# The final stage of a decoder step: cache keys turned by VectorE in 32x32 blocks, and scores as small products by row group and head strip

### Which function is being tuned?

```
DEC_BATCH, DEC_SEQ, PAST_LEN, PAGE_SIZE, HEAD_DIM = 8, 4, 4096, 128, 128     # 4 heads C, 4 heads D
# forgetting attention (C): 32 pages of 128 keys per sequence, through page_table
F = jnp.cumsum(jnp.concatenate([lfp.astype(F32), logf], axis=1), axis=1)
o_c = fox_attend(cq, F[:, P:], P + jnp.arange(L), jnp.concatenate([kp, ck], 1),
                 jnp.concatenate([vp, cv], 1), F, kpos)
#   s = einsum('bqhd,bkhd->bhqk', q, k) + Fq - Fk; softmax(s) @ v
# dilated windows (D): branches (128, 1), (512, 4), (2048, 16) over a buffer of 2,048 keys
parts = [gather_branch(dq, kcat, vcat, q_loc, slopes, dil, win // dil) for win, dil in D_BRANCHES]
o_d = merge_branches(parts).astype(x.dtype)
o = jnp.concatenate([o_c.reshape(b, L, W_C) * jax.nn.silu(cg), o_d.reshape(b, L, W_D) * jax.nn.silu(dg)], -1)
y = x + o @ w_out          # prompt and sample
```

### What was edited?

Keys are no longer turned by TensorE. VectorE transposes the whole 128x512 key tile of an item from SBUF to SBUF, which turns each 32x32 block in place in its own row group: a row group of 32 partitions then holds, for its 32 keys, the channels of a head in four blocks. A score is the sum over four channel blocks j; the product of a row group, a head strip and a block has a contraction of 32 rows, 32 weights and up to 256 columns (8 items of 32 keys). So a group of 8 items takes 4 x 4 x 4 = 64 products, and row group r writes PSUM bank r. The queries are copied once into the four row groups (`qrep`). ScalarE copies the four banks in one instruction, in an order in which the way back into columns stays as it was, in two halves of up to four items. To make room, the head outputs have one buffer in place of two (its next load waits for the last product of the block before), both kinds of attention share a PSUM bank for the weighted values, and several hand-offs move to other slots.

```diff
+PAGES = 8
+GROUPS = -(-ITEMS // PAGES)
+FOX_GROUPS = NPG // PAGES
...
-        kt = big[:, 4096:8192].rearrange("p (s h t) -> p s h t", s=2, h=H)
-        o_first = big[:, 8192:12288]
+        kt = big[:, 4096:12288].rearrange("p (s n c) -> p s n c", s=2, n=PAGES)
+        o_words = sbuf("o_words", [P, 4096])
+        o = o_words.rearrange("p (k n) -> p k n", k=KT)
...
             def load_heads(blk):
-                if blk >= 2:
-                    pool.wait_ge(s["y_made"], 4 * (blk - 1))
+                if blk:
+                    pool.wait_ge(s["y_made"], 4 * blk)
                 n = blk % 4
-                pool.dma_start(o[blk % 2], ...).then_inc(o_loaded[blk % 2], 16)
+                pool.dma_start(o, ...).then_inc(s["o_loaded"], 16)
...
-            def turn_keys(it):
-                pe.wait_ge(k_loaded[it % RING], 16 * (it // RING + 1))
-                if it >= 2:
-                    wait_copy(pe, it - 2)
-                for hh in range(H):
-                    last = pe.transpose(k.ps[it % 2][:, hh * P:(hh + 1) * P], kring[:, it % RING, hh * P:(hh + 1) * P], k.c("ident"))
-                last.then_inc(s["k_turned"], 1)
...
-                for hh in range(H):
-                    last = pe.matmul(k.ps[2][32 * hh:32 * hh + 32, 0:n * P], keep[:, 0, hh, :], kt[:, at % 2, hh, 0:n * P], start=True, stop=True)
+                f = int(g >= FOX_GROUPS)
+                for j in range(4):
+                    for row in range(4):
+                        lane = slice(32 * row, 32 * row + 32)
+                        for hh in range(H):
+                            last = pe.matmul(k.ps[row][32 * hh:32 * hh + 32, 0:n * 32], qrep[lane, f, j, hh, :],
+                                             kt[lane, at % 2, 0:n, (4 * hh + j) * 32:(4 * hh + j + 1) * 32], start=(j == 0), stop=(j == 3))
                 last.then_inc(s["rows_made"], 1)
...
                 if q in (0, NPG + 1):
                     pe.wait_ge(s["exp_done"], 2 * b + f + 1)
-                    if b:
-                        pe.wait_ge(s["res_done"], 2 * (b - 1) + f + 1)
+                    if 2 * b + f:
+                        pe.wait_ge(s["ov_ready"], 2 * b + f)
...
-                    last = pe.matmul(k.ps[4 + f][32 * hh:32 * hh + L, 0:P], ...
+                    last = pe.matmul(k.ps[4][32 * hh:32 * hh + L, 0:P], ...
...
             for b, p in slots:
-                if b < B:
-                    turn_keys(ITEMS * b + p)
...
-                if b < B and p % G == 1 and p > G:
-                    score(b, p // G - 1)
-                if b < B and p % G == 3 and p > G:
-                    turn_scores(b, p // G - 1)
+                if b < B and p % PAGES == 1 and p > PAGES:
+                    score(b, p // PAGES - 1)
+                if b < B and p % PAGES in (3, 4) and p > PAGES:
+                    turn_scores(b, p // PAGES - 1, p % PAGES - 3)
...
-        def take_keys(eng, copy, it, kept):
-            b, p = divmod(it, ITEMS)
-            at, i = GROUPS * b + p // G, p % G
-            eng.wait_ge(s["k_turned"], it + 1)
-            if at >= 2 and i < 2:
-                eng.wait_ge(s["rows_made"], at - 1)
-            copy(kt[:, at % 2, :, i * P:(i + 1) * P], k.ps[it % 2].rearrange("p (h t) -> p h t", h=H)).then_inc(s[kept], 1)
...
+            def turn_keys(it):
+                dve.wait_ge(k_loaded[it % RING], 16 * (it // RING + 1))
+                b, p = divmod(it, ITEMS)
+                at = GROUPS * b + p // PAGES
+                if at >= 2 and p % PAGES == 0:
+                    dve.wait_ge(s["rows_made"], at - 1)
+                dve.transpose(kt[:, at % 2, p % PAGES, :], kring[:, it % RING, :]).then_inc(s["k_turned"], 1)
...
-                if b and p == 32:
+                if b and p == 33:
                     keep_output(b - 1, 0)
-                if b and p == 34:
+                if b and p == 35:
                     result(b - 1, 0)
...
-                act.copy(srow[:, 0:n], k.ps[2][:, 0:n]).then_inc(s["rows_kept"], 1)
+                act.copy(srow[:, 0:n].rearrange("p n a r -> p a n r"),
+                         k.ps4.rearrange("p (a n) -> p a n", a=4)[:, :, 0:n * 32].rearrange("p a (n r) -> p a n r", r=32)).then_inc(s["rows_kept"], 1)
```

More of the change, by code:

```diff
@@ L1710, in in_group @@
 def in_group(g):
-    return min(G, ITEMS - G * g)
+    return min(PAGES, ITEMS - PAGES * g)
 def value_step(q):
@@ L1728, in finish @@
         wout = big[:, 0:4096].rearrange("p (i k n) -> p i k n", i=4, k=KT)
-        kt = big[:, 4096:8192].rearrange("p (s h t) -> p s h t", s=2, h=H)
-        o_first = big[:, 8192:12288]
-        srow = big[:, 12288:12800]
-        pr = big[:, 12800:12800 + 2 * 656].rearrange("p (s n g) -> p s n g", s=2, g=GR)
-        strips = big[:, 14112:14368]
+        kt = big[:, 4096:12288].rearrange("p (s n c) -> p s n c", s=2, n=PAGES)
+        pr = big[:, 12288:13600].rearrange("p (s n g) -> p s n g", s=2, g=GR)
@@ L1734, in finish @@
+        strips = big[:, 13600:13856]
+        ov = big[:, 13856:14112].rearrange("p (f n) -> p f n", f=2)
         kring = k.rstd[:, 0:RING * HD].rearrange("p (r c) -> p r c", r=RING)
-        o_second = sbuf("o_second", [P, 4096])
-        o = [x.rearrange("p (k n) -> p k n", k=KT) for x in (o_first, o_second)]
-        wout_left = o_first.rearrange("p (i k n) -> p i k n", i=4, k=KT)
+        o_words = sbuf("o_words", [P, 4096])
+        o = o_words.rearrange("p (k n) -> p k n", k=KT)
+        wout_left = o_words.rearrange("p (i k n) -> p i k n", i=4, k=KT)
@@ L1748, in finish @@
         mx, sm, rs, res = [sbuf(n, [P, 2, GR]) for n in ("mx", "sm", "rs", "res")]
-        mrow, mdiag, ov = sbuf("mrow", [GR, 2]), sbuf("mdiag", [GR, 2, GR]), sbuf("ov", [P, 2, P])
+        mrow, mdiag = sbuf("mrow", [GR, 2]), sbuf("mdiag", [GR, 2, GR])
         k_loaded = [sem(f"k_loaded{i}") for i in range(RING)]
         v_loaded = [sem(f"v_loaded{i}") for i in range(VRING)]
-        w_loaded, o_loaded, y_stored = [sem(f"wo_loaded{i}") for i in range(4)], [sem(f"op_loaded{i}") for i in range(2)], [sem(f"y_stored{i}") for i in range(2)]
+        w_loaded, y_stored = [sem(f"wo_loaded{i}") for i in range(4)], [sem(f"y_stored{i}") for i in range(2)]
@@ L1819, in _ @@
                     load_weights(1)
[L1820 to L1823, removed]
+                if b + 1 < BLOCKS:
+                    load_heads(b + 1)
+                if b == BLOCKS - 1:
+                    pool.wait_ge(s["y_made"], 4 * BLOCKS)
                     for i in range(4):
@@ L1832, in _ @@
             for j in range(4):
-                pool.dma_start(y[:, 256 * j:256 * j + 256], ystrip[32 * j:32 * j + 32, :]).then_inc(s["sample_stored"], 16)
+                pool.dma_start(y[:, 256 * j:256 * j + 256], strips[32 * j:32 * j + 32, :]).then_inc(s["sample_stored"], 16)
             pool.wait_ge(s["sample_stored"], 64)
@@ L1872, in score @@
             def score(b, g):
                 at, n = GROUPS * b + g, in_group(g)
-                for p in range(max(0, n - 2), n):
-                    wait_copy(pe, ITEMS * b + G * g + p)
+                pe.wait_ge(s["k_turned"], ITEMS * b + PAGES * g + n)
                 if at:
                     pe.wait_ge(s["rows_kept"], at)
-                keep = k.wins if g >= FOX_GROUPS else k.foxs
-                for hh in range(H):
-                    last = pe.matmul(k.ps[2][32 * hh:32 * hh + 32, 0:n * P], keep[:, 0, hh, :], kt[:, at % 2, hh, 0:n * P], start=True, stop=True)
+                else:
+                    pe.wait_ge(s["x_kept"], 1)
+                    pe.wait_ge(s["snew_ready"], 1)
+                    pe.wait_ge(s["queries_copied"], 1)
@@ L1886, in turn_scores @@
                 at, n = GROUPS * b + g, in_group(g)
                 pe.wait_ge(s["rows_kept"], at + 1)
[L1888 to L1891, removed]
+                if at or half:
+                    pe.wait_ge(s["scores_taken"], 2 * at + half)
+                else:
+                    pe.wait_ge(s["fbias_kept"], 1)
@@ L1892, in turn_scores @@
+                for i in range(4 * half, min(4 * half + 4, n)):
+                    last = pe.transpose(k.ps[5][:, (i % 4) * P:(i % 4 + 1) * P], srow[:, i, :, :].rearrange("p a r -> p (a r)"), k.c("ident"))
                 last.then_inc(s["scores_turned"], 1)
@@ L1916, in weigh @@
                 for hh in range(H):
-                    last = pe.matmul(k.ps[4 + f][32 * hh:32 * hh + L, 0:P], weights[:, L * hh:L * hh + L], rows[:, hh * P:(hh + 1) * P],
+                    last = pe.matmul(k.ps[4][32 * hh:32 * hh + L, 0:P], weights[:, L * hh:L * hh + L], rows[:, hh * P:(hh + 1) * P],
                                      start=first, stop=final)
@@ L1925, in output @@
                     pe.wait_ge(s["res_done"], 2 * b + f)
+                if f and b + 1 < B:
+                    pe.wait_ge(s["shifted"], 2 * b + 3)
                 pe.matmul(k.ps[6][:, 400 + GR * f:400 + GR * (f + 1)], k.c("ones"), sm[:, f, :], start=True, stop=True).then_inc(s["sums_made"], 1)
```

(57 more changed lines are left out.)

76 lines of the change are left out of this document (35 added, 41 removed).

### What did one profiled run look like?

The page is one execution under the profiler, slowest core; times in us unless marked ns, Lnnn a source line. Parts: engine busy times, 40 slices in busy tenths (PEclk is TensorE's granted clock), DMA queues, the critical chain, the costliest instruction groups (busy, mean ns, idle before and its releaser), DMA issues. The chain is left out here.

```text
span 4776.3 us, 54651 instructions
## 1 busy us (share of the span) xinstructions
PE 4251.7 (89%) x20754; PEld 2624.7 (55%) x20754; DVE 1656.9 (35%) x3815; ACT 1055.5 (22%) x1695; POOL 161.0 (3%) x69
## 2 busy tenths in 40 slices
PE   4897989889889879897999999999989998999997
PEld 2475665747455445453565665656565655454443
DVE  3364554637221222211233242415142434222221
ACT  2232332323110110111222222222122222221221
POOL 0000000000000000000000000000000000000000
PEclk7898989999899989898999999999999999999998
DMA  3406023140110020300101010101010013888886
GB/s 100 150 6 179 7 85 102 19 163 6 38 38 18 20 37 18 110 29 10 36 19 36 18 36 18 36 18 45 10 54 25 30 36 120 262 257 270 277 250 224
DMA packets 259046, 383.12 MB, mean 80 GB/s; under 512 B 23497, under 2 KB 163086, under 8 KB 256106
## 3 DMA queue, kind: packets, MB, share of 16 engines
q1 hardware_dynamic: 198678, 190.05, 14.2%
q10 hardware_dynamic: 51408, 157.31, 10.0%
q0 software_dynamic: 8720, 32.38, 1.9%
HBM read 332.10 MB, written 114.56 MB: 94 GB/s over the span
## 5 line engine op out<-in xcount | busy, mean ns | idle before, releaser
L434 PE MATMUL ps<-xT,big 128*128 128x416 f32 x5120 | 1836.5, 520 | 142.4 <-issue 87.1
L434 PEld LDWEIGHTS ps<-xT,big 128*128 128x128 f32 x5120 | 983.8, 193 | 968.0 <-issue 968.0
L447 DVE TENSOR_TENSOR big<-ps,rstd 128x416 f32<-128x416 f32 x260 | 153.7, 591 | 1297.0 <-PE ps L434 1296.8
L1542 PE MATMUL ps<-big 128*128 128x512 f32 (+3 forms) x640 | 290.6, 536 | 16.4 <-DVE cmaxD L1628 4.8
L2008 DVE COPY big<-ps 128x512 f32<-128x512 f32 x156 | 107.7, 691 | 404.9 <-PE ps L1869 404.9
L1869 PEld LDWEIGHTS ps<-pack,rstd 128*128 128x128 f32 x1248 | 157.3, 145 | 165.3 <-issue 140.9
L1308 PE MATMUL ps<-big,wout 128*128 128x416 f32 x640 | 227.3, 517 | 18.9 <-DMA big<-scr_o 18.9
L468 ACT ACTIVATE big<-big 128x416 f32<-128x416 f32 x80 | 43.0, 547 | 788.7 <-DVE big L447 788.7
L1869 PE MATMUL ps<-pack,rstd 128*128 128x128 f32 x1248 | 195.4, 281 | 17.8 <-DMA rstd<-in_cache_win_k 16.9
L1308 PEld LDWEIGHTS ps<-big,wout 128*128 128x128 f32 x640 | 122.8, 192 | 122.7 <-issue 103.2
L2008 ACT COPY big<-ps 128x512 f32<-128x512 f32 x156 | 91.5, 586 | 415.1 <-PE ps L1869 412.5
(11 more groups left out here) (426 smaller groups left out, 5041.6 us busy)
## 6 DMA issues: line engine op xcount, KB each, us to landing
rstd<-in_cache_fox_k SPq DMA_DIRECT2D x256, 256.0 KB, 3.9
vring<-in_cache_fox_v ACTq DMA_DIRECT2D x256, 256.0 KB, 4.1
out_win_k_sample<-in_cache_win_k ACTq DMA_DIRECT2D x8, 4088.0 KB, 30.6
out_win_v_sample<-in_cache_win_v ACTq DMA_DIRECT2D x8, 4088.0 KB, 42.7
big<-in_w_in_even SPq DMA_DIRECT2D x36, 512.0 KB, 10.0
big<-in_w_in_odd SPq DMA_DIRECT2D x36, 512.0 KB, 6.6
rstd<-in_cache_win_k SPq DMA_DIRECT2D x56, 256.0 KB, 4.2
vring<-in_cache_win_v ACTq DMA_DIRECT2D x56, 256.0 KB, 4.3
```

Of the source, the lines that this page charges most:

```text
L434: last = pe.matmul(k.ps[at % 2][:, 0:CH], k.w[:, j, m * P:(m + 1) * P], k.xT[:, j, n * CH:(n + 1) * CH], start=(j == 0), stop=(j == KT - 1))
L447: last = dve.tensor_tensor(out, src, r, ALU.mult)
L1542: last = pe.matmul(k.ps[ch][:, 0:n], Q[:, 0, i * P:(i + 1) * P], Q[:, 1, j * P:j * P + n], start=True, stop=not diag)
```

### How long did it take before?

| | us |
|---|---|
| median of three runs | 4791.33 (4785.94 to 4795.66) |
| profiled execution, its own time | 4778.15 |
| its span | 4776.3 |
| PE busy in the span | 4251.7 (89%) |
| PEld busy | 2624.7 (55%) |
| DVE busy | 1656.9 (35%) |
| ACT busy | 1055.5 (22%) |
| POOL busy | 161.0 (3%) |

### Faster or slower?

Faster: a run takes 1.5% less time than it did.

| | before | changed |
|---|---|---|
| median of four runs each | 4790.69 us | 4722.51 us (4706.69 to 4728.37) |
| profiled execution, its own time | 4778.15 us | 4725.55 us |
| span | 4776.3 us | 4723.7 us |

The changed kernel takes 0.9852 of the time before, with a 95% interval of 0.9826 to 0.9879: 1.5% faster, 68 us by the medians. The forecast was 4746 us, within 4700 to 4820.

The account below looks back on a forecast made before the run. TensorE was taken as the final stage's bound, with DMA engines close behind. Seven sequences at 5 us each and about 10 us from the first sum to 45 us, so 4746 us; range 4700 to 4820 us.

Parts of the forecast that it names:

- TensorE no longer turns the cache keys: Final stage: 39 key turns of 0.53 us, 20.7 us a sequence, leave TensorE; with the old scores 29.5 us go.
- The price of the new products: Final stage: five groups of 128 records, 28 ns each by partial overlap, add 3.6 us a group, 18 us a sequence.
- The danger that the prediction named: Row groups don't overlap: 58 ns a record, 37 us added a sequence, about 4870 us; chance of slower 0.22.
- VectorE's room: VectorE swaps copies of 0.69 us for twice as many transposes of about that size and has room for them.
- The hand-offs: Two new hand-offs to TensorE, the shared bank of weighted values and the single head-output buffer, cost 3 us a sequence.
- The cap by the DMA engines: DMA share of 0.87 lets a sequence shrink by little more than a tenth; 5 us taken for each of seven.
- TensorE's own gain: TensorE's work in a final-stage sequence falls by 8 to 9 us after added products and hand-offs.

### Why was the prediction right, and where its terms were off?

The change made the kernel 1.5% faster, 4790.69 to 4722.51 us, and the forecast was 4746 us. The way was right, and TensorE was the bound as supposed. But the sum came near in part by luck: a limit on the gain was put too low by 17 us, and a loss of 12 us at the end of the stage was not in the sum at all.

**The main cause: TensorE no longer turns the cache keys.** The prediction took 0.53 us an item for this, 165 us in all. With as many transposes put back on TensorE as pure work, all else as in the changed kernel, the time was 4833.49 us in one run: 121 us more than the changed kernel (109 us by the length of the stage in the two traces) and 50 us more than the kernel before it ran beside. So without this removal the change would be a loss, and with it the gain is 68 us.

**The price of the new products: right in kind, mis-sized.** The prediction supposed partial overlap of row groups, 28 ns a record and 3.6 us for a group of eight items. It is 21 ns and 2.69 us at full clock. That smallness alone doesn't explain this was shown by order: with all products of one row group in a row the same work took 38 ns a record, 4.80 us a group, and the kernel 130 us more. The Trainium skill, page "TensorE: Matmul & The Clock Gate", section "The mechanism", states that weight loads overlap with running products only when the row group differs. The two orders agree with that in direction (21 against 38 ns), though they don't separate weight loads from products, nor row groups from PSUM banks, which change together here. The danger that the prediction named, 58 ns a record and 4870 us, did not come up even in the bad order. Over the stage the products still hold TensorE longer than those of before, 130.3 against 87.4 us busy.

**VectorE's room: right on average.** 312 transposes at 691 ns each replace 156 copies at the same price, and VectorE is busy 298 of 726 us in the stage.

**The hand-offs: 3 us a sequence were put down, 3.7 us came, and mostly not where they were looked for.** Take the six stretches of one sequence each that run from slot 31 to slot 31, where both kernels do the same product. TensorE was idle 31.3 us in them before and 53.8 us after. The shared bank gave 2.2 us a sequence, as supposed. The single buffer of head outputs, the other half of that term, cost nothing that shows: its only wait is at the start of the stage, 15.1 us against 11.5. In its place came 1.6 us a sequence that the prediction didn't see. The next projection product waits about 0.5 us, three times a sequence, until VectorE has added the last result (0.69 us); by the timelines the key transposes on TensorE used to cover that, which no run tests. TensorE's wait for keys, 13.4 us over the six sequences, did not go away either. It now comes by way of VectorE: a key tile lands late, VectorE waits for it, and the score columns and maxima that TensorE needs stand behind it in VectorE's order (12.0 us, with 2.7 us for maxima before).

**The cap by the DMA engines: the step that missed.** TensorE's own gain, hand-offs taken off, was put at 8 to 9 us a sequence, but then a sequence was let shrink by 5 us only, because the DMA share was 0.87. It shrank by 7.8 us on the mean, from 89.1 to 81.3 us, with a mean share of 0.88: near the sum without the cap. With half of the score products left out it shrank to 75.6 us at a share of 0.91, and TensorE's idle time stayed the same, 53.8 us over six sequences, so TensorE still set the pace. The average share was no wall.

Where full DMA engines do hold the kernel is one place, the last seven slots of a sequence, which have no projection: there the share is 1.02 to 1.05 and 384 to 388 GB/s flow. From slot 31 to slot 38 the same six sequences took 107.5 us before, 103.4 us changed and 102.4 us with half of the products. Nearly all of the gain lies in the other slots. Taking a wait away in this place moved it. With the copy out of the shared bank ahead, all seven waits of 2.2 us vanished, but TensorE's wait for score columns grew from 9.0 to 23.0 us and its idle time over six sequences stayed at 53.7 us; the kernel took 0.9867 of before, within its uncertainty of 0.9852. With the columns put ahead of the keys as well it took 0.9849, and the wait stood at the maxima. With seven eighths of the later loads of head outputs left out these slots took 91.6 us in the one trace, but the timed runs (0.9842 of before) don't tell a gain from none, so what those loads cost stays open.

**What the prediction left out: the clock.** The stage's granted clock fell from 0.93 to 0.88. In a hand-over TensorE is idle for several us, the clock falls toward half (1.2 GHz), and the next products run there. None of the eight groups of 224 columns took less than 3.7 us; with transposes right in front of them they took about 2.5 us at full clock. With the transposes back and TensorE busier, the clock was 0.93 and the products cost 109.8 us in place of 130.3, the rest of TensorE's work 23 us less. These 43 us, and 10 us less of idle time, are why 161.7 us of added transposes lengthened the stage by only 109 us in the traces. It works the same way against a removal.

**What the prediction also left out: the end of the stage.** After the last of these six stretches the changed kernel took 90.8 us to the end, against 78.7. The granted clock there was 0.66 against 0.77, and TensorE was busy 9.0 us more and idle 3.1 us more. With half of the products it still took 89.7 us, and with the early copy 91.6, so neither the amount of these products nor the shared bank explains it. Its cause stays open.

By the traces the sum is this: 16.1 us gained from the start of the stage to the first of the six stretches (the prediction had about 14), 46.9 us in the six (it had 30), and 12.1 us lost behind them (it had about 1 gained).

### What carries over to other kernels?

Small products in 32x32 tiles were worth their many records here only in the right order: with row groups and PSUM banks taken in turn the kernel gained 68 us, and with one after another it took 4842.94 us, more than before. Put the row group in the inner loops. When work moves from a bound engine to an idle one, look at what stands behind it in the idle engine's program order: a wait for a transfer there is handed on to everyone who waits for that engine. Look, too, at what the removed work was hiding: an addition of 0.69 us that was free before became a wait of 0.5 us. And read a DMA share by stretches: a mean of 0.87 did not cap the gain, while seven slots at 1.04 gave almost none of it.

### What did the runs show of the hardware?

- Float32 products of 32 rows, 32 weights and 256 columns: 21 ns a record where row groups and PSUM banks alternate every four strips, 38 ns where they don't, at full clock.
- A group of 128 such records with 224 columns took 4.10 us at a granted clock of 0.50 (4162.65 to 4166.75 us in the changed kernel) and 2.54 us at 1.00 (at 4191.59 us in the kernel with transposes put back), a factor of 1.6.
- VectorE's block transpose of 128x512 float32 from SBUF to SBUF takes 691 ns, as long as its copy of the same size out of PSUM.
- ScalarE's copy of four PSUM banks at once, 128x1024, took 1012 ns, less than two copies of 128x512 at 586 ns.
- After some us without work TensorE's granted clock was 0.57 to 0.72 over 4310 to 4324 us and 0.98 over the next 6 us, in which it was always busy.
- One core's DMA engines moved 384 to 388 GB/s in four stretches of 4 to 6 us where their share was 1.02 to 1.05, and 394 GB/s in one of the kernel before.
- In the changed kernel TensorE stood still 3.25 us at 4308.7 us, after four of the eight weighting records of an item, where the profile names no releaser. The kernel with small loads of head outputs has one such stop of 1.80 us. No run here explains them.
